# A decoder step on eight cores: the first FFN reads weighted x and gets its root behind the matmuls, filler matmuls stand at the start, and the column-saving sums elsewhere are taken out

## The diff under test

Two sets of edits.

1. **First FFN of superblock 0.** `xn` is filled with x times the norm's weight as soon as x lands (ScalarE and VectorE, half each); squares go to tiles of their own (`sqx`), each block's root to a tile of its own (`frs`). `gate_up(late=True)` multiplies the gate sum by the root on VectorE, takes Silu, multiplies the up sum by the root on VectorE, and then multiplies the two: three VectorE operations for each `j` and block where there was one. The first weight transfer waits for nothing, the next two for the first part of x of blocks two and three. `vecs` goes first on ScalarE's queue. 176 filler matmuls (128x128 by 128 columns, 44 groups of 4) on `ones_d` are put in; nothing reads their result.
2. **Column saving taken out** in `tail` (both places), `ple` of superblock 0 and `gk_low`. The sums are again 8 matmuls (2 for `osq`), `gk_low` is 8 whole matmuls of 16 output rows. The bias of the decay gate goes back into the matmul as a 17th row. The GpSimd adds are gone altogether, as are 18 VectorE adds of `ple`.

```diff
-            self.load_gu(1, 0, after=self.hk(sb, b0[0], b0[1], 1))
-            self.load_gu(1, 1, after=self.hk(sb, b0[0], b0[1], 7))
-            after = self.hk(sb, b1[0], b1[1], 7)
+            self.load_gu(1, 0)
+            self.load_gu(1, 1, after=self.hk(sb, b1[0], b1[1], 0))
+            after = self.hk(sb, b2[0], b2[1], 0)
+            pf, kf = self.psn()
+            for i in range(FILL):
+                self.mm(pf[:, 0:128], [(self.ones_d[:, :], self.ones_d[:, :])] * 4, [('ones_d',)], [kf], prio=-0.01)
...
+                    if k % 2 == 0:
+                        self.act(o, i, AF.Copy, rk, wk, scale=g)
+                    else:
+                        fw.add('dve', lambda e, o=o, i=i, g=g: e.tensor_scalar_mul(out=o, in0=i, scalar1=g), rk, wk, cost=0.16 + sz / 960.0)
+                for k in range(KC):
+                    self.square(sb, k, st, sz, 'act' if k % 2 == 0 else 'dve', dst=(sqx,))
...
+                if late:
+                    g, r = self.fgt, self.frs[bi]
+                    self.tt(g[:, ss, 0:sz], psg[:, 0:sz], r[:, :], ALU.mult, [pkg] + K(r), K(g, ss))
+                    self.act(sg[:, ss, 0:sz], g[:, ss, 0:sz], AF.Silu, K(g, ss), K(sg, ss), tbl='st')
+                    self.tt(g[:, ss, 0:sz], psu[:, 0:sz], r[:, :], ALU.mult, [pku] + K(r), K(g, ss))
+                    self.tt(hid[:, :], g[:, ss, 0:sz], sg[:, ss, 0:sz], ALU.mult, K(g, ss) + K(sg, ss), K(hid))
+                    continue
...
-            if few:
-                r = rf[bi][:, 0:sz]
-                rk = K(rf[bi])
-                if c == 1:
-                    self.tt(r, sq[:, 0, 0:sz], sq[:, 1, 0:sz], ALU.add, K(sq, (0, 1)), rk)
...
-                for k in range(KC):
-                    g = 32 * (k % 4)
-                    ins = e.matmul(R(p_[g:g + 32, 0:sz]), lhsT=self.gkw[:, k * 32:(k + 1) * 32], rhs=xn[:, k, st:st + sz],
-                                   start=k < 4, stop=k >= 4, skip_group_check=True)
+            self.mm(p_[0:16, 0:sz], [(self.gkw[:, k * 16:(k + 1) * 16], xn[:, k, st:st + sz]) for k in range(KC)],
+                    [('gkw',)] + self.xk(sb, st, sz), [pk])
...
-            if hd < 3:
-                n = 1
-                self.ptt(osq[:, 0, 0:sz], osq[:, 0, 0:sz], osq[:, 1, 0:sz], ALU.add, K(osq, range(2)), K(osq, 0))
...
-                        self.ptt(a, xn[:, 0, st:st + sz], xn[:, 1, st:st + sz], ALU.add, self.xk(sb, st, sz, (0, 1)), ak)
...
+                r = self.norm_rstd(sb, st, sz, 'G')
+                self.norm_apply(sb, V_FFN2, st, sz, r)
```

More of the change, by code:

```diff
@@ L285, in schedule @@
                     last = {o['engine']: o for o in sorted(v.ops, key=lambda o: o['t']) if o['engine'] != 'pe'}
-                    rel = max([fin[o['i']] + self.LAT[(o['engine'], 'pe')] for o in last.values()])
+                    rel = max([fin[o['i']] + self.LAT[(o['engine'], 'pe')] for o in last.values()] + [fin[i]])
                     bisect.insort(banks, (rel, v.bank, tuple(last.values())))
@@ L457, in mmcost, with mm @@
         return c
-    def mm(self, out, pairs, reads, writes, start=True, stop=True, skip=False):
+    def mm(self, out, pairs, reads, writes, start=True, stop=True, skip=False, prio=0.0):
         n = len(pairs)
@@ L467, in fn @@
             return ins
-        self.fw.add('pe', fn, reads, writes, cost=sum(self.mmcost(r, l) for l, r in pairs))
+        self.fw.add('pe', fn, reads, writes, cost=sum(self.mmcost(r, l) for l, r in pairs), prio=prio)
     def psn(self, ring=None):
@@ L550, in mm_split, with gate_up @@
                     start=i == 0, stop=i == parts - 1)
-    def gate_up(self, sb, which, at=None, after=()):
+    def gate_up(self, sb, which, at=None, after=(), late=False):
         at = at or {}
@@ L638, in load_x @@
                          eng='act' if first and bi == 0 and q % 4 == 2 else 'sp')
-            if first and bi == 0:
-                self.fw.add('act', lambda e: e.dma_start(out=self.vecs.h[:], in_=self.vecs_d), writes=[('vecs',)],
-                            dma='c_vecs', cost=0.2)
-        if first:
-            self.load_consts()
     def alloc_wgu(self):
@@ L688, in phase_A @@
             at.setdefault(6 + n, []).append(f)
-        self.gate_up(sb, 1, at, after)
+        self.gate_up(sb, 1, at, after, first)
         self.run_down(sb, 1, V_MIX, self.S0_first if first else None)
```

97 lines of the change are left out of this document (43 added, 54 removed).

## The program it belongs to

```python
def _rmsnorm(x, g):
    y = xf * rsqrt(mean(xf * xf, axis=-1) + EPS)
    return y * g
def _swiglu(x, w_gate, w_up, w_down):
    return (silu(x @ w_gate) * (x @ w_up)) @ w_down

h  = x + 0.5 * _swiglu(_rmsnorm(x, ffn1_norm), ffn1 weights)        # phase A
xn = _rmsnorm(h, mix_norm);  z = xn @ w_in                          # phase M
u, q, k, v, gk_lr, g, ga, gb = split(z)
a_out = pooled means of u -> pool_w, pool_scale
gk = log_sigmoid(gk_lr @ w_gk_up + b_gk) / 16
o  = gated linear attention(q, k, v, gk), then _rmsnorm(o, gla_norm) per head
h  = h + (sigmoid(ga) * a_out + sigmoid(gb) * (o * silu(g))) @ w_out
h  = h + 0.5 * _swiglu(_rmsnorm(h, ffn2_norm), ffn2 weights)        # phase C
h  = h + sigmoid(_rmsnorm(h, ple_norm) @ w_ple_gate) * (p @ w_ple_proj)
y  = _rmsnorm(h, final_norm)
```

## Baseline

| | |
|---|---|
| median of 3 runs | 1635.74 us (1633.42 to 1840.05) |
| profiled execution, its own time | 1635.74 us |
| its span (slowest core, core 0) | 1633.9 us |
| spans of the 8 cores | 1616.9 to 1633.9 us |
| TensorE (PE) busy | 1538.1 us, 94% |
| VectorE (DVE), ScalarE (ACT), GpSimd (POOL) busy | 718.4, 600.1, 289.8 us |
| DMA | 153.17 MB, mean 94 GB/s |

### Profiler output for the unedited kernel

One profiled execution on the slowest core, in us unless ns is written; L12 is line 12 of the kernel. 1 busy time (PEld: TensorE's weight loads), 2 busy tenths in 40 slices (PEclk: granted clock), 3 DMA queues, 4 the chain that ended last, 5 costly groups with the idle time before them and its releaser, 6 DMA issues.

```text
span 1633.9 us, 25711 instructions; the slowest of 8 cores (1616.9 to 1633.9 us)
## 1 busy us (share of the span) xinstructions
PE 1538.1 (94%) x9133; PEld 864.1 (53%) x9133; DVE 718.4 (44%) x1222; ACT 600.1 (37%) x1155; POOL 289.8 (18%) x467
## 2 busy tenths in 40 slices
PE   4999999998979879999999999999999979999996
PEld 2666666665646446666654444445555534444444
DVE  5222136675858542222378221235666652211246
ACT  3112114665565441231164111116666542111236
POOL 0212000111111122210143221001013121320013
PEclk9999999999999989999999999999999999999998
DMA  6688643588671346762504988221358015896102
GB/s 155 92 112 113 125 73 58 139 144 157 139 136 53 78 104 102 113 106 37 89 9 94 228 147 136 53 37 20 67 85 133 4 30 78 125 144 113 18 1 103
DMA packets 80683, 153.17 MB, mean 94 GB/s; under 512 B 9520, under 2 KB 22192, under 8 KB 80560
## 3 DMA queue, kind: packets, MB, share of 16 engines
q0 software_dynamic: 53856, 110.35, 44.2%
q1 hardware_dynamic: 26016, 40.51, 8.5%
q10 hardware_dynamic: 688, 0.68, 0.2%
HBM read 243.23 MB, written 18.61 MB: 160 GB/s over the span
## 4 chain that ended last, share of the span: by engine, by line
PE 86%; DMA 6%; DVE 3%; ACT 2%; issue 2%; POOL 1%; SPq 0%; DVEq 0%; ACTq 0%; POOLq 0%
PE ps L465 83%; DMA wfm<-win_fm 2%; DMA wgu<-w2g 2%; DMA h<-xT 1%; DVE xn L428 1%; PE ps L1115 1%; DMA wgu<-w2u 0%; ACT L423 0%; PE ps L1191 0%; PE ps L1198 0%; ACT nrs_60 L423 0%; PE ps L1193 0%; DVE osb L428 0%; DVE osb L433 0%; POOL wv L449 0%
## 5 line engine op out<-in xcount | busy, mean ns | idle before, releaser
L465 PE MATMUL ps<-xn,wgu 128*128 128x512 bf16 (+2 forms) x3520 | 639.9, 345 | 19.6 <-DMA wgu<-w2g 9.5
L465 PEld LDWEIGHTS ps<-xn,wgu 128*128 128x128 bf16 x3520 | 346.1, 99 | 312.6 <-issue 31.4
L465 PE MATMUL ps<-xn,wfm 128*128 128x384 bf16 (+2 forms) x1600 | 313.8, 347 | 5.7 <-DMA wfm<-win_fm 4.4
L423 ACT ACTIVATE fsg<-ps 128x384 f32<-128x384 f32 (+2 forms) x252 | 130.2, 519 | 483.0 <-PE ps L465 468.3
L465 PEld LDWEIGHTS ps<-xn,wfm 128*128 128x128 bf16 x1600 | 154.7, 99 | 130.9 <-issue 18.4
L423 ACT ACTIVATE xn<-h 128x320 bf16<-128x320 f32 (+2 forms) x132 | 71.6, 548 | 302.5 <-DVE h L428 291.5
L428 DVE SCALAR_TENSOR_TENSOR h<-ps,h 128x512 f32<-128x512 f32 (+2 forms) x120 | 71.6, 597 | 202.5 <-PE ps L465 202.3
L465 PE MATMUL ps<-xn,wpg 128*128 128x384 bf16 (+3 forms) x384 | 66.8, 321 | 3.9 <-DVE xn L428 3.9
L465 PE MATMUL ps<-wv,xn 128*128 128x256 bf16 (+1 forms) x544 | 65.6, 273 | 1.5 <-DMA wv<-win_v 1.3
L449 POOL TENSOR_TENSOR osq<-osq 128x384 bf16<-128x384 bf16 (+2 forms) x15 | 15.2, 1014 | 276.1 <-ACT osq L423 276.0
L442 POOL DMA_DIRECT2D wgu<-w1g x44 | 23.5, 534 | 202.4 <-PE ps L465 179.1
(11 more groups left out here) (2078 smaller groups left out, 2180.3 us busy)
## 6 DMA issues: line engine op xcount, KB each, us to landing
wfm<-win_fm POOLq DMA_DIRECT2D x80, 256.0 KB, 11.8
wgu<-w1g POOLq DMA_DIRECT2D x44, 256.0 KB, 5.3
wgu<-w1u POOLq DMA_DIRECT2D x44, 256.0 KB, 7.3
wgu<-w2g POOLq DMA_DIRECT2D x44, 256.0 KB, 4.2
wgu<-w2u POOLq DMA_DIRECT2D x44, 256.0 KB, 5.2
wv<-win_v POOLq DMA_DIRECT2D x8, 512.0 KB, 9.5
S0b<-sgla POOLq DMA_DIRECT2D x16, 256.0 KB, 10.1
wpg<-wpg POOLq DMA_DIRECT2D x16, 256.0 KB, 6.2
```

The costliest lines, as they stand in the source:

```text
L423: self.fw.add('act', lambda e: e.activation(out=R(out), in_=R(in_), func=func, **kw), reads, writes, cost=0.19 + n / 1200.0, tbl=tbl, prio ...
L465: ins = e.matmul(R(out), lhsT=l, rhs=r, start=(start and i == 0), stop=(stop and i == n - 1), skip_group_check=skip)
```

## Measured

About level: a run takes 0.42% less time than it did.

| | before | after |
|---|---|---|
| median on the same chip | 1633.69 us (5 runs) | 1629.15 us (5 runs) |
| ratio, 95% interval | | 0.9958 [0.9939, 0.9978], 3.6 to 10 us less |
| profiled execution, its span | 1635.74, 1633.9 us | 1626.5, 1624.8 us |
| PE, DVE, ACT, POOL busy | 1538.1, 718.4, 600.1, 289.8 us | 1561.5, 767.6, 609.6, 242.1 us |

Within 2%, and a little faster: about 7 us by the ratio, where 10.5 were forecast.

The account below looks back on a forecast made before the run. TensorE was taken to bound the kernel, busy 1538.1 of 1633.9 us, through its columns and 96 us of waiting. Terms +15.5 - 3 - 13 - 5 - 2 - 3 = -10.5 took 1635.7 to 1625 us, range 1612 to 1641 us.

Parts of the forecast that it names:

- columns: Sums after `w_out`, `osq`, `ple` of superblock 0 and `gk_low`: more matmul columns for TensorE, +15.5 us.
- change of superblocks: Between superblocks: 18 adds leave busy VectorE, against more multiplies ahead of the third block's; -2 us (-6 to +2).
- superblock 1's mixer: At its end: a third slice of matmuls fills the wait for the output projection; -3 us (-6 to +1).
- start: First FFN's beginning: slice 0 of all blocks runs first, slice 1 starts near 32 us; -3 us (-5.5 to +3).
- slices of the first FFN: First FFN of superblock 0: VectorE's added operations stay covered by TensorE's products in each block; 0 us.
- heads and end of superblock 0's mixer: Transfers no longer queue behind GpSimd's adds: heads -5 us (-8 to 0), mixer end -13 us (-17 to -6).
- No TensorE wait on `wgu`: Sign at superblock 0's mixer end: TensorE no longer waits for the second FFN's weights.
- small gain for VectorE: At the two mixer ends: without GpSimd adds on the shared SBUF interface, VectorE speeds up a little; outside the sum.
- rival (b): Start: first weights take turns with x's first block, first products about as late; start 0 to +3, 1628 to 1631 us; 0.10.
- Rival (a): Whole kernel: added columns outweigh removed waits at mixer end and heads, so slower, 1645 to 1649 us; chance 0.20.
- Rival (c): Whole kernel: every named wait goes, -27 us in full; half way gives 1617, ends 1609 to 1618 us; chance 0.15.
- rival (d): First FFN: VectorE bounds it; at 0.9 us an operation 66 blocks cost 14 us, 1639 us; chance 0.05.

Follow-up runs that it names:

- strips_ple: Changed kernel without fillers, with the earlier low-rank gate products, VectorE's running PLE gate sums put back and root-tile counter advanced; 1612.82 us profiled, ratio 0.9888.
- early_prefetch: Kernel before, all GpSimd adds kept, second FFN's first three weight slices issued ahead of the last adds; 1624.74 us profiled, ratio 0.9947.

## Review

### Why the prediction was right, and where it was off

The time came out at 7 us less where 10.5 were forecast, inside the range. That it is so near is in part luck: the columns and the change of superblocks missed by 6.6 us one way, superblock 1's mixer by 3.3 us the other. Term by term (columns of a stretch worked out at 0.426 ns as in the prediction, the gate's products by the distances above; what a mixer or the change gained is the measured difference of the stretch less these columns, so it hangs on them):

| term | forecast | measured |
|---|---|---|
| columns | +15.5 | +20.0 (9.1 in superblock 0's mixer, 2.8 at the change, 8.1 in superblock 1's) |
| start | -3 | -2.4 |
| slices of the first FFN | 0 | 0.0 (slice 1 to A0) |
| heads and end of superblock 0's mixer | -5 - 13 = -18 | -8.8 - 9.1 = -17.9 |
| change of superblocks | -2 | +2.9 - 2.8 = +0.1 |
| superblock 1's mixer | -3 | +1.8 - 8.1 = -6.3 |
| not in the sum | | +0.6 (P0 to M1) |
| sum | -10.5 | -5.9 in the profile |

**The failed step is in the columns.** The prediction put it: "Bias row, f32 mask and smaller gate weights change no duration that a row shows: 0." The smaller gate weights turn 20 products over 128 partitions into products over 17, and nearly each costs 0.2 us: 3.8 us by the starts, 3.0 by the experiment. No row of before showed a narrow product next to a full one, so it should have been bounded from both sides instead of put at nothing. `gk_low` itself was put at 4.6 and measured 5.3. With 20.0 for 15.5 the sum comes to -6.0.

**Superblock 0's mixer: right, and for its reason.** The forecast named one cause, transfers behind adds in GpSimd's queue. Two runs show it from both sides: moving the issue alone, with all adds kept, gains 5.3 us there; putting one add back costs 6.7 us. The other 6 of the 17.9 us are not assigned. TensorE's idle time in this stretch fell by 14.5 us (medians 32.7 and 18.2); the rest goes by the better pace, which was not tested. The rows were those of core 0, where TensorE waited 8.4 us for these weights and the median core 5.5, so the size had some luck in it. "No TensorE wait on `wgu`", "one wait of some 2 us on VectorE" (2.65, with five small ones) and "issued 15 us or more before their use" came true; so did "no wait on `wfm` or `wv` behind head three". Of the small gain for VectorE that the prediction set beside the sum the traces show nothing: before, its 128x512 f32 multiplies take 692 ns while a GpSimd add runs and 692 ns without one (medians over eight cores).

**Start: right in size, with two errors that nearly cancel.** Slice 1 was to start near 32 us and starts at 33.5 (median), so 1.5 us of the gain of 3.9 are missing; the backlog on VectorE, for which 1 us was taken off, didn't come, as TensorE has no idle time from 36 to 268 us on any core. The 27.05 us for x were one core's and the earliest of eight; over the eight the last part landed at 29.0 us before and 28.0 after. So the first slice's weights did not make it late. They did make x's first block late, 15.5 where it was 10.2 us (medians), and that is rival (b)'s mechanism; but the first products still came 12 us earlier. The Trainium skill (DMA: Bandwidth & Descriptors, Queues, rings and completion order) says that a DMA engine serves its queues in turn; these times agree with what the prediction read from it, a later first block and a last part no later. "Most stand ahead of the first product" was wrong for the fillers: half do. On the clock, "they are used up long before 27 us, so slice 0 of block three would again run slowly" was right on five of eight cores and wrong on three, though the last fillers ran up to 23.9 us. On core 5, after 1.46 us without work, ten products of 384 columns took 32.06 - 30.44 = 1.62 us, the 2.4 GHz level; on core 0, after 2.45 us, they took 33.56 - 30.74 = 2.82 us, the 1.2 GHz level. The Trainium skill (TensorE: Matmul & The Clock Gate, The HAM clock gate) says that idling brings the slow clock back: five cores agree, with pauses of 1.6 to 3.4 us, and three, with pauses of 1.2 to 1.7 us, kept the fast level.

**Each slice: right.** VectorE took 135.34 us there (149 put) and TensorE never waited for it: 245.61 of 247.5 us busy, the rest at the start of the stretch.

**Change of superblocks: the gain did not come.** The text named the counterweight (seven multiplies instead of three ahead of the third block's) and took the other side. It measured +0.1 beside the columns: the adds taken from VectorE were replaced by earlier multiplies for superblock 1, and it stayed full. `strips_ple` shows that the adds were no burden there: with them the stretch is 3.1 us shorter, about the 2.8 us of columns.

**Superblock 1's mixer: right in kind, twice the size.** The wait for `mix` went from 6.08 to 2.56 us, 3.5 of the 6.3, and `early_prefetch` shows the same fall by the issue alone. The other 2.8 rest on the columns: the experiment found no price for the narrow products in this stretch, and without their 1.6 us the term is -4.7.

Rival (a) (columns win) was to decide once mixer end and heads gave less than 8 us; they gave 17.9. Rival (c) missed, as columns cost more and the change of superblocks gave nothing; rival (d) is excluded, as TensorE doesn't wait inside the first FFN.

### What to carry to other kernels

A transfer issued from an engine's queue inherits everything that stands ahead of it: look first at what it queues behind, and move the issue before paying TensorE to take the work away. Here 8.3 us were to be had without any columns, and giving up columns everywhere cost 8.6 us in the gate's products. Price a product by its columns and by how many partitions it and its neighbours contract. When an edit drops a use of a rotating tile, look at which later pairs now share one. And read a landing time or a wait on all eight cores before it goes into a sum.

### What the runs showed of the hardware

- A matmul that contracts 17 or 64 partitions between full ones takes 236 to 240 ns from start to start at 320 columns where a full one takes 136, and 316 to 319 at 512 columns where it takes 216. Its predecessor takes 232 ns at 320 columns (136 otherwise) and 258 at 384 (162 otherwise). 17 and 64 cost the same between full ones; where the next matmul is over 64 partitions too, at 384 columns 64 take 173 ns and 17 and 128 take 258 to 264.
- Eight matmuls on four strips of 32 output rows take 0.39, 0.44 and 0.55 us for 320, 384 and 512 columns, a third of what the same eight take one behind the other.
- The granted clock reads 0.86 from 0 to 25 us with products and fillers there and 1.00 before the change, with TensorE idle for 20 of the 25 us, while single matmuls ran at the slow level in both. At the start the distances between starts tell the level, the granted clock doesn't.
